# The low part of the next weight unit, moved behind a half product's step in the recurrence

## The edit

In VectorE's loop over the half products, `split_lo` (the `w_lo` of the unit that `ahead(n)` names, one in each even half product) stays where it was for the half products of the first three tiles. From half product 6 on it comes behind the step instead of ahead of it, and so also behind the conditioning sums and the gates of that half product. No instruction is added or removed, and the other engines' programs stay as they are.

```diff
@@ -1278,8 +1278,9 @@
                 kind, i = TILES[n // 2]
                 if step_at(n):
                     pass_k(*step_at(n))
-                for unit in ahead(n):
-                    split_lo(unit)
+                if n < 2 * HEAD_TILES:
+                    for unit in ahead(n):
+                        split_lo(unit)
                 if n in ADA_SUM:
                     e = ADA_SUM[n]
                     sum_groups(e)
@@ -1290,6 +1291,9 @@
                     bound_gates(i, int(kind == "fb"))
                 if step_at(n):
                     step(*step_at(n))
+                if n >= 2 * HEAD_TILES:
+                    for unit in ahead(n):
+                        split_lo(unit)
                 if n % 2 and kind == "fb":
                     start_head(i)
                 if n == 2 * HEAD_TILES - 1:
```

## The program it belongs to

```python
mod = jnp.einsum('bd,de->be', jax.nn.silu(cvec), p['ada_w'][l]) + p['ada_b'][l]
...
proj = jnp.einsum('bld,de->ble', h, p['w_in'][l])
q, ff, fb, iv, g, hy = jnp.split(proj, cuts, axis=-1)
...
def step(S, inp):                      # chunkwise S_t = diag(f_t) S_{t-1} + k_t v_t^T
    ...
    scores = jnp.einsum('bhjd,bhid,bhjid->bhji', qi, ki, decay)
    o = jnp.einsum('bhji,bhiv->bhjv', scores, vi) + jnp.einsum('bhjd,bhdv->bhjv', qi * jnp.exp(b), S)
    ...
```

## Baseline

| what | value |
|---|---|
| time, median of 3 runs | 965.72 us (965.31 to 966.74) |
| the profiled execution's own time | 964.18 us |
| its span | 962.4 us |
| TensorE matmul (PE) busy | 924.2 us, 96% |
| TensorE weight load (PEld) busy | 824.1 us, 86% |
| VectorE (DVE) busy | 621.0 us, 65% |
| ScalarE (ACT) busy | 338.7 us, 35% |
| w_lo on VectorE (L1038), whole kernel | 106 times, 1225 ns each |
| w_hi on ScalarE (L711), whole kernel | 106 times, 1053 ns each |
| loads of raw, 512 KB each | 138, median 3.7 us from issue to landing |

### Its profile

The page is one execution under the profiler, slowest core; times in us unless marked ns, Lnnn a source line. Parts: engine busy times, 40 slices in busy tenths (PEclk is TensorE's granted clock), DMA queues, the critical chain, the costliest instruction groups (busy, mean ns, idle before and its releaser), DMA issues.

```text
span 962.4 us, 13808 instructions
## 1 busy us (share of the span) xinstructions
PE 924.2 (96%) x5602; PEld 824.1 (86%) x5602; DVE 621.0 (65%) x809; ACT 338.7 (35%) x599; POOL 28.0 (3%) x38
## 2 busy tenths in 40 slices
PE   6899999999999999998999999999999999999996
PEld 3359898998898899587889899889999988999985
DVE  3854664965967976799486766445666634566655
ACT  1645333324333324232463433212333321233332
POOL 1110000100000000002000000000000000000000
PEclk9999999999999999999899999999999999999999
DMA  8836233244233433409021222221222222122102
GB/s 274 281 110 219 85 131 109 74 154 137 64 114 135 153 126 112 131 1 240 22 88 53 91 77 70 101 72 66 67 88 66 88 89 66 66 78 77 44 1 109
DMA packets 34406, 99.36 MB, mean 103 GB/s; under 512 B 3767, under 2 KB 11959, under 8 KB 33576
## 3 DMA queue, kind: packets, MB, share of 16 engines
q1 hardware_dynamic: 30920, 86.14, 26.8%
q0 software_dynamic: 3264, 12.35, 4.8%
q10 hardware_dynamic: 160, 0.00, 0.0%
HBM read 95.31 MB, written 3.16 MB: 102 GB/s over the span
## 4 chain that ended last, share of the span: by engine, by line
PE 78%; DVE 13%; ACT 3%; DMA 2%; issue 2%; SPq 1%; ACTq 0%; DVEq 0%
PE ps L1518 22%; PE ps L1519 22%; PE ps L1520 22%; PE ps L1739 3%; PE ps L1538 2%; DMA xin<-in_x_sample 2%; DVE w_lo L1038 1%; PE ps L1751 1%; PE ps L1602 1%; SPq L570 1%; PE ps L1875 1%; PE ps L1546 1%; ACT w_hi L711 1%; PE ps L1759 1%; DMA raw<-in_slots 1%
## 5 line engine op out<-in xcount | busy, mean ns | idle before, releaser
L1518 PE MATMUL ps<-h_hi,w_hi 128*128 128x320 f32 x1152 | 360.7, 313 | 5.6 <-ACT padf L716 2.9
L1520 PE MATMUL ps<-h_hi,w_lo 128*128 128x320 f32 x1152 | 355.9, 309 | 0.0
L1519 PE MATMUL ps<-h_lo,w_hi 128*128 128x320 f32 x1152 | 355.9, 309 | 0.0
L1518 PEld LDWEIGHTS ps<-h_hi,w_hi 128*128 128x128 f32 x1152 | 216.5, 188 | 7.2 <-ACT padf L716 3.4
L1519 PEld LDWEIGHTS ps<-h_lo,w_hi 128*128 128x128 f32 x1152 | 216.5, 188 | 0.1
L1520 PEld LDWEIGHTS ps<-h_hi,w_lo 128*128 128x128 f32 x1152 | 216.3, 188 | 0.0
L1038 DVE TENSOR_TENSOR w_lo<-raw,w_hi 128x1024 fp32r<-128x1024 f32 x106 | 129.4, 1225 | 111.0 <-ACT w_hi L711 107.5
L711 ACT ACTIVATE w_hi<-raw 128x1024 fp32r<-128x1024 f32 x106 | 110.9, 1053 | 94.8 <-PE ps L1520 91.6
L1519 PE MATMUL ps<-w_lo,a_hi 128*128 128x512 f32 x220 | 85.6, 389 | 0.0
L1518 PE MATMUL ps<-w_hi,a_hi 128*128 128x512 f32 x220 | 85.6, 389 | 0.0
L1520 PE MATMUL ps<-w_hi,a_lo 128*128 128x512 f32 x220 | 85.6, 389 | 0.0
(11 more groups left out here) (267 smaller groups left out, 1040.4 us busy)
## 6 DMA issues: line engine op xcount, KB each, us to landing
raw<-in_slots SPq DMA_DIRECT2D x138, 512.0 KB, 3.7
raw<-in_slots SPq DMA_DIRECT2D x24, 256.0 KB, 6.9
xin<-in_x_sample SPq DMA_DIRECT2D x4, 512.0 KB, 11.5
grow<-gates POOLq DMA_DIRECT2D x2, 1024.0 KB, 12.9
x<-in_x_sample POOLq DMA_DIRECT2D x2, 1024.0 KB, 13.8
out_y_sample<-x SPq DMA_DIRECT2D x4, 512.0 KB, 3.1
decay<-in_decay POOLq DMA_DIRECT2D x1, 1280.0 KB, 11.4
ktab<-in_ktab POOLq DMA_DIRECT2D x1, 1024.0 KB, 13.3
```

Source lines behind the costliest of these rows:

```text
L1518: mm(out, lhs[0], rhs[0], start=first, stop=False)
L1519: mm(out, lhs[0], rhs[1], start=False, stop=False)
L1520: return mm(out, lhs[1], rhs[0], start=False, stop=last)
```

## A guess before measuring

The prediction took TensorE to bound the recurrence; losses of 3.3 + 2.7 + 3.1 and about 0.3 us in head 0 sum to 9.4 us, with 975.0 us forecast, between 970.0 and 979.0.

## Timing with the edit

New time over old: 1.0129, so slower.

The changed kernel takes 979.61 us (median of 4, 973.98 to 981.64) against 966.23 us for the kernel before in the same comparison: a ratio of 1.0129, with a 95% interval of 1.0092 to 1.0166, or 12.5 us on 965.72. Its profiled execution, the slowest of the four, took 981.64 us, with a span of 979.6 us and a mean granted clock of 0.986 (before: 962.4 us and 0.995).

A forecast was written before the change was run, and what follows sets the result against it.

The forecast's parts named there:

- The bound: TensorE in the recurrence, 110 to 350 us: waits only in short pieces, otherwise full, so can't win back 9.4 us.
- No gain on QQ: VectorE, first level: 1.22 us w_lo leaves, the finishing half product's w_lo enters; QQ starts as before, three waits (2.9 us) stay.
- The lateness and its two parts: VectorE, two half products later: w_lo 3.3 us late, 1.22 us pushed back plus 2.1 us behind QQ, TU and scores.
- the unit after next: Raw buffer ring: the late w_lo frees this unit's buffer; its transfer leaves right after, and ScalarE's w_hi waits for it.
- The sum by head: TensorE's losses in the recurrence: 3.3 + 2.7 + 3.1 us, and about 0.3 in head 0, 9.4 us in all.
- The other side: Transfers leave early enough and QQ gains 1.22 us: three level waits vanish, 2.9 us, giving 962.8 us; chance of faster 0.09.

## Looking back

### Why the direction and the mechanism held, and the size fell short

**The measured outcome.** The change makes the kernel 12.5 us slower (965.72 to about 978; the median is 979.61, ratio 1.0129). The main cause is a chain of buffers, not the arithmetic on VectorE: a `w_lo` that comes 3.2 us later frees its `raw` buffer later, the next unit's transfer into that buffer leaves later, ScalarE's `w_hi` waits for it, and behind `w_hi` in ScalarE's program stands the copy of a conditioning row that TensorE is about to turn. TensorE's waits for that row rose from 0.6 to 5.8 us, and in head 1 it waits 2.43 us for a piece of the conditioning weights that is late by the same chain. With the copy of the row put ahead of `w_hi`, and VectorE left as in the changed kernel, the waits for the row were gone, the wait for the piece was 0.7 us, and the kernel took 966.99 us, a ratio of 1.0011 (0.9989 to 1.0033) to the kernel before. That one swap on another engine gives back all but about 1 us of the loss.

**The bound.** The prediction said that TensorE bounds the recurrence and can't win back what it waits. It held: the recurrence grew by 10.65 us (241.56 to 252.21 us). The Trainium skill, "Perfetto Trace Analysis", section "Optimization Strategy", advises to look for the gaps on the limiting engine and follow their semaphores to the instruction that ends them; here that leads from three gaps on TensorE over ScalarE and a transfer to a 1.23 us subtraction on VectorE.

**No gain on QQ.** The prediction said that taking a `w_lo` of 1.2 us from in front of a head's first QQ is cancelled by another one that enters VectorE's gapless chain where the head before is finished. It held: QQ starts 12.49 us after the reciprocal, against 12.50 us before, and TensorE's three waits at the level products add up to 3.1 us against 2.9. When the `w_lo` of the finishing half products was left where it was, those waits did vanish, but the waits for the row stood at 6.6 us and the kernel took 974.70 us.

**The lateness and its two parts.** The prediction made the `w_lo` that matters 3.3 us late: 1.2 us from the chain, 2.1 us from the QQ, decay and scores operations that pass it. Measured: 3.2 us in head 2. With only that `w_lo` moved in heads 1 to 3 (the 2.1 us alone) the recurrence grew by 5.27 us, near the 5 us expected. One reading was off without a cost: the buffer goes to the next unit and not to "the unit after next", as ScalarE and VectorE split no other unit between that `w_lo` (258.97 before) and the `w_hi` that needs the transfer (263.77).

**The sum by head.** The prediction added 0.3 us in head 0, 3.3 in head 1, 2.7 in head 2 and 3.1 in head 3, 9.4 us. The trace has 0.62, 4.16, 2.34 and 3.53 us, 10.65 us. Three heads are within 0.5 us. In head 1 the term had the wrong carrier: I let the row's turn be late, but a piece of the conditioning weights is needed earlier, and its transfer, released by the `w_lo` of the first level, was late too. It left some 5 us later against the head's other marks and took 11.16 us instead of 3.3, TensorE waited 2.43 us for it, and then the turn found its row ready. The rest of head 1 is mostly the clock (below), about 1.7 us; without it the head would have grown by some 2.5 us and the recurrence by some 9 us. So the waits as such were not set too small, and that head 1 came near its term is luck: a transfer that the prediction did not have stood in for a wait that did not come.

**The granted clock was left out.** The sum took every wait at its length. But TensorE's clock fell to the lower of its two levels (1.2 in place of 2.4 GHz) for part of the time behind some of the waits: 0.83 of full speed on average between 200 and 210 us, against 1.00 before, which is about 1.7 us of TensorE's time (an estimate: 0.17 of 10 us). The same kernel, with three `w_lo` moved, showed both: a wait of 2.12 us with the clock at 1.00 and 1.57 us lost in head 1, and a wait of 2.36 us with 0.83 and 3.40 us lost. With matmuls that nobody reads inside the waits the clock stayed at 1.00 there and the kernel took 969.12 us, against 972.88 us without them on the same chip (976.65 us on another). The Trainium skill, "TensorE: Matmul & The Clock Gate", section "What's actually happening", says that the clock is gated by how busy the engine has been; the rows with and without the filling agree. The length of a wait alone does not decide it: behind the longest one, 3.31 us in head 3 of the changed kernel, the clock was 1.00.

**What stays open.** The median, 979.61 us, lies 0.6 us above the upper end that I gave (979.0), and 12.5 us by the ratio are some 2 us more than the recurrence's 10.65. Where they go is not settled, as one execution alone was profiled, and it is the slowest. In it 3.4 us were lost ahead of the first moved `w_lo`, where both kernels run the same instructions, with a clock down to 0.83 between 40 and 50 us (before: 1.00), and 3.15 us behind the recurrence, with 0.53 between 470 and 480 us (before: 0.79 between 460 and 470). Whether the change makes such losses more frequent is not shown.

**The other side.** The forecast named 962.8 us as the way to be faster, if QQ gained and the transfers were in time. With only the first level's `w_lo` moved, which is the best case for it, the waits at the level products fell from 2.9 to 1.3 us and the time was 964.70 us, a ratio of 0.9993 (0.9974 to 1.0011): no difference that the runs can tell.

### What to carry to other kernels

An operation that is early by its own consumer can still be the last reader of a ring buffer: before moving it back, follow what its buffer is loaded with next and what stands behind that load in the program of every engine that waits for it. A cheap repair is often on the waiting engine: here a copy that needed no transfer stood behind one that did, and swapping the two was worth 12 us in the changed kernel. And waits of two microseconds on TensorE can cost more than their length, because the clock may fall behind them.

### What the runs showed of the hardware that was not expected

- The same 512 KB load took 3.2 to 3.3 us in the four kernels that issued it 0.5 us ahead of GpSimd's stores of the gates (two of 4 KB) and the states (128 KB), and 11.16, 9.75, 9.46 and 9.64 us in the four that issued it 2.5 us behind the last of them; there it landed 1.2 to 1.6 us after the store of the states. Between 190 and 195 us of the changed kernel the DMA engines moved 20 GB/s. That the stores are what slows it was not tried by itself.
- The granted clock fell behind some waits of 2 us and not behind others: 2.05 us (the finishing half products left alone) and 2.36 us (three `w_lo` moved) with 0.83 in the 10 us around them, but 2.12 and 2.33 us of the three-moved kernel and 3.31 us of the changed kernel with 1.00. The executions of the three-moved kernel spread over 10.5 us in one comparison (967.57 to 978.08), with mean clocks from 0.994 to 0.986; those of the kernel before over 6.5 us (963.24 to 969.77).
